# The setup stage taken out of a hybrid decoder step: inputs normed and turned inside the first retention head, sample projections through the page rings

**Profile.** The page is one execution under the profiler, slowest core; times in us unless marked ns, Lnnn a source line. Parts: engine busy times, 40 slices in busy tenths (PEclk is TensorE's granted clock), DMA queues, the critical chain, the costliest instruction groups (busy, mean ns, idle before and its releaser), DMA issues. The chain is left out here.

```text
span 1782.9 us, 28358 instructions
## 1 busy us (share of the span) xinstructions
PE 1593.1 (89%) x8308; PEld 1183.9 (66%) x8308; DVE 1015.0 (57%) x1819; ACT 653.8 (37%) x1819; POOL 1013.8 (57%) x1927
## 2 busy tenths in 40 slices
PE   5868899989989996899999999999998997599999
PEld 1236667666666764677777778777786774476886
DVE  2459876568487533565655677445667665235421
ACT  2232232232232321355654565545554465210100
POOL 4649867668587434885547877555688555200000
PEclk9989999999999998999999999999999998799999
DMA  8665677876767655663447543375346405344341
GB/s 296 226 203 174 214 240 229 258 250 226 254 213 242 222 167 200 214 219 113 147 150 242 183 161 124 125 249 176 125 151 213 157 24 185 95 157 142 120 140 61
DMA packets 188058, 324.88 MB, mean 182 GB/s; under 512 B 17441, under 2 KB 84138, under 8 KB 179698
## 3 DMA queue, kind: packets, MB, share of 16 engines
q1 hardware_dynamic: 137970, 205.55, 36.1%
q10 hardware_dynamic: 46864, 109.10, 17.5%
q0 software_dynamic: 3072, 8.43, 1.2%
HBM read 278.48 MB, written 44.53 MB: 181 GB/s over the span
## 5 line engine op out<-in xcount | busy, mean ns | idle before, releaser
L597 POOL TENSOR_TENSOR s_ring<-s_ring,s_q_row 128x1024 f32<-128x1024 f32 x128 | 306.7, 2410 | 116.4 <-DVE s_h_lo L1002 57.3
L1103 PE MATMUL s_z<-g_w_hi,s_h_hi 128*128 128x512 f32 x512 | 221.5, 433 | 23.9 <-DVE g_w_lo L1007 12.4
L1639 PE MATMUL s_z<-g_w_hi,g_h_tile 128*128 128x512 f32 x512 | 222.5, 435 | 20.8 <-PEq L779 10.3
L1388 ACT ACTIVATE s_p<-s_sc,s_neg_max 128x1024 f32<-128x1024 f32 (+4 forms) x192 | 167.7, 877 | 129.0 <-DVE s_neg_max L1563 99.3
L1105 PE MATMUL s_z<-g_w_hi,s_h_lo 128*128 128x512 f32 x512 | 205.2, 401 | 0.0
L1641 PE MATMUL s_z<-g_w_hi,g_h_tile 128*128 128x512 f32 x512 | 203.8, 398 | 0.0
L1104 PE MATMUL s_z<-g_w_lo,s_h_hi 128*128 128x512 f32 x512 | 203.5, 397 | 0.0
L1640 PE MATMUL s_z<-g_w_lo,g_h_tile 128*128 128x512 f32 x512 | 202.8, 396 | 0.0
L604 DVE TENSOR_REDUCE s_scores<-s_ring 128x16 f32<-128x1024 f32 x128 | 151.4, 1211 | 12.0 <-POOL s_ring L597 11.4
L1688 PE MATMUL s_o<-s_v,s_aT 128*128 128x128 f32 x1088 | 153.0, 281 | 5.3 <-ACT s_aT L1369 5.3
L1563 DVE TENSOR_REDUCE s_unit_min<-s_sc 128x1 f32<-128x1024 f32 (+7 forms) x128 | 122.6, 985 | 42.2 <-PE s_sc L1705 30.8
(11 more groups left out here) (239 smaller groups left out, 3287.5 us busy)
## 6 DMA issues: line engine op xcount, KB each, us to landing
s_ring<-in_cache_k SPq DMA_DIRECT2D x256, 256.0 KB, 3.4
s_ring<-in_cache_v SPq DMA_DIRECT2D x256, 256.0 KB, 3.3
g_h_tile<-h_split_scratch ACTq DMA_DIRECT2D x64, 1024.0 KB, 5.4
w_raw<-in_w_in SPq DMA_DIRECT2D x8, 2048.0 KB, 10.1
x_in<-in_x_prompt SPq DMA_DIRECT2D x16, 512.0 KB, 6.8
s_table<-c_rope_ret ACTq DMA_DIRECT2D x64, 128.0 KB, 3.7
s_w_raw<-in_w_in ACTq DMA_DIRECT2D x32, 256.0 KB, 4.1
u_scratch<-s_gate POOLq DMA_DIRECT2D x32, 256.0 KB, 3.7
```

The lines of the kernel that those rows point to most:

```text
L597: pool.tensor_tensor(slot[:], slot[:], bc(R.q_row[:].unsqueeze(1), [P, 2, 512]), ALU.mult).then_inc(R.keys_times_q, 1)
L1103: pe.matmul(b[:], hi[:, c, :], g.w_hi[:, wc, :], start=(wc == 0), stop=False)
L1388: act.activation(dst, score_bank[e % 2][:, 0:w], ACT.Exp, bias=neg_max[a % 2][:, m:m + 1], scale=-1.0, accum_out=sums[a % 2][:, m, u:u + 1 ...
L1639: pe.matmul(z_bank[:], hi, g.w_hi[:, c, :], start=(c == 0), stop=False)
```

**Timings so far.**

- median of 3 runs: 1782.7 us (1777.9 to 1784.32)
- the profiled execution's own time: 1784.63 us
- its span: 1782.9 us
- busy TensorE, VectorE, ScalarE, GpSimd: 1593.1, 1015.0, 653.8, 1013.8 us
- moved by DMA: 324.88 MB, mean 182 GB/s

**Computes.**

```python
h = rms_norm(x, norm_g)                        # x: prompt 2048 x 1024, sample 8 x 1024
z = h @ w_in                                   # 1024 x 4096: ret q,k,v,gate | diff q,k,v,gate, 512 columns each
# group A, retention, 4 heads of 128: rotary on q and k, chunks of 128 rows, a state of 128 x 128 per head
# group B, differential attention, 4 heads: RMS norm and rotary on q and k, two softmax maps of 64 dims,
#   a = softmax(s1) - lam * softmax(s2);  o = a @ v
#   a sample attends to 4096 cached keys and values, in 32 pages of 128 found by page_table, and to its own
u = concat(rms_norm(o_ret) * silu(ret_gate), rms_norm(o_diff) * (1 - lam_init) * silu(diff_gate))
y = x + u @ w_out
# outputs: y, the new k and v (prompt and sample), the new retention states (prompt and samples)
```

**Change tried.** The setup stage is gone. x comes in a ring of four tiles in retention's head 0: ScalarE squares and scales a tile by its rstd (from GpSimd), TensorE turns it in two halves, and VectorE copies each half into `g.hT` with the gain `norm_g`, now held per partition. The sample rows are one such tile, the third. Head 0's weights are loaded and split at the start of the retention stage like those of the other heads. The eight groups of `w_in` for the samples come as quarter groups (256 KB, one entry) through the rings of cached pages, and are multiplied on TensorE in four column groups of 128 columns, into the bank that the rows of samples use: the group of q (4) in retention's first two slots, the other seven in attention, in slots 0 to 57. The retention ring has 6 entries instead of 7, and the plans of the cached rows move. q of the samples is normed and rotated in retention, k in the final stage, where the sample steps begin two slots later. The constants are loaded in retention too. The diff, cut to its core:

```diff
...
-def setup_stage(nc, io, g):
-    with ExitStack() as ctx:
...
+            self.order += [("w", n, i) for n, i in self.weights.get(s, [])]
...
+    if kind == "w":
+        ring_free(sp, R, n)
+        at = 512 * R.groups[r]
+        for i in range(2):
+            c = 2 * j + i
+            sp.dma_start(R.ring[n % R.depth][:, i, :], io["w_in"][0, c * P:(c + 1) * P, at:at + 512]
+                         ).then_inc(R.ring_loaded[n % R.depth], 16)
+        return
...
+def row_weights_pe(pe, g, R, s):
+    for n, i in R.weights.get(s, []):
+        if i == 0:
+            done = len([own for own in R.own if own + 1 <= s])
+            if done:
+                pe.wait_ge(R.row_dve, ROW_DVE * done)
+            if n >= 1:
+                pe.wait_ge(R.z_taken, n)
+        R.wait_loaded(pe, ("w", n, i))
+        slot = R.slot(("w", n, i))
+        for x in range(2):
+            c = 2 * i + x
+            for j in range(COLS):
+                last = pe.matmul(R.row_bank[CW * j:CW * j + NS, 0:P], g.hsT[:, c, :], slot[:, x, j * P:(j + 1) * P],
+                                 start=(c == 0), stop=(c == DC - 1))
+        last.then_inc(R.weights_used, 1)
...
-RET_VALUES = [1, 1, 1, 1, 1, 1, 2]
-RET_PLAN = [(spread(0, [2, 3, 3, 2, 3, 3]), 5, spread(10, RET_VALUES))] + [
-    (spread(end - 11, [2, 1, 2, 2, 2, 1, 1, 1, 1, 1, 0, 2]), end, spread(end + 5, RET_VALUES))
-    for end in (17, 29, 41, 53)]
+RET_VALUES = [1, 1, 1, 1, 2, 2]
+RET_PLAN = [(spread(4, [2, 2, 2, 3, 2, 3, 2]), 10, spread(15, RET_VALUES))] + [
+    (spread(end - 10, [2, 1, 2, 2, 2, 1, 1, 1, 1, 1, 2]), end, spread(end + 5, RET_VALUES))
+    for end in (21, 32, 43, 54)]
+RET_GROUPS = [(4, spread(0, [2, 2]))]
...
+DIFF_GROUPS = [
+    (0, [0, 0, 1, 2]), (1, [3, 3, 4, 5]), (2, [6, 6, 7, 8]),
+    (3, [25, 26, 27, 28]), (5, [30, 31, 32, 33]),
+    (6, [49, 50, 51, 52]), (7, [54, 55, 56, 57]),
+]
+DIFF_ROWS = Rows(5, 3, DIFF_PLAN, SLOTS, DIFF_GROUPS)
...
-RET_ROWS = Rows(0, 7, RET_PLAN, RET_SLOTS)
+RET_ROWS = Rows(0, 6, RET_PLAN, RET_SLOTS, RET_GROUPS)
+XRING = 4
...
+            load_x(0)
+            sp.dma_start(g.ident[:], io["c_ident"]).then_inc(ident_loaded, 16)
+            sp.dma_start(norm_gT[:], io["norm_g"].rearrange("a (c p) -> p (a c)", p=P),
+                         allow_slow_non_contiguous=True).then_inc(gain_loaded, 16)
+            load_x(1)
+            load_x(2)
+            sent = 0
+            while sent < DC // 2:
+                row_load(sp, io, g, R, sent)
+                sent += 1
+            load_x(3)
...
+            def square_x(n):
+                act.wait_ge(x_loaded[n % XRING], 16 * (n // XRING + 1))
+                if n:
+                    act.wait_ge(x_squared, n)
+                act.activation(x_junk[0:rows[n], :], x_in[n % XRING][0:rows[n], :], ACT.Square, scale=D ** -0.5,
+                               accum_out=x_ms[0:rows[n], n:n + 1]).then_inc(x_squared, 1)
+
+            def scale_x(n):
+                act.wait_ge(x_rstd_ready, X_BATCH[n] + 1)
+                at = x_in[n % XRING][0:rows[n], :]
+                act.activation(at, at, ACT.Copy, scale=x_rstd[0:rows[n], n:n + 1]).then_inc(x_scaled, 1)
...
+            for c in range(DC):
+                load_weights(0, c)
             for s in range(TABLES - 1):
                 load_table(s)
+            for n in range(3):
+                square_x(n)
+            scale_x(0)
+            for c in range(2):
+                split_w(0, c)
             for n in range(2):
                 split_h(n)
+            for c in range(2, DC):
+                split_w(0, c)
+            scale_x(1)
+            scale_x(2)
+            square_x(3)
...
+            def norm_x(b):
+                lo, hi = X_BATCHES[b]
+                pool.wait_ge(x_squared, hi + 1)
+                part = slice(0, rows[lo])
+                ms, y = x_ms[part, lo:hi + 1], x_rstd[part, lo:hi + 1]
+                t, h = x_t[part, 0:hi + 1 - lo], x_h[part, 0:hi + 1 - lo]
+                if lo == hi:
+                    chain.link(pool.tensor_scalar(ms, ms, EPS, None, ALU.add))
+                    rsqrt_steps(pool, chain, y, ms, t, h)
+                else:
+                    chain.link(pool.tensor_tensor(ms, ms, bc(g.pool_c[:, C_EPS:C_EPS + 1], [P, 2]), ALU.add))
+                    rsqrt_in_loop(pool, chain, g, y, ms, t, h)
+                pool.sem_inc(x_rstd_ready, 1)
...
+            def keep_x(n, half):
+                dve.wait_ge(x_turned, X_TURN[n, half] + 1)
+                if n == X_SAMPLE:
+                    dve.tensor_tensor(g.hsT[:], bank["x"][:, 0:DC * NS].rearrange("p (c r) -> p c r", c=DC),
+                                      bc(norm_gT[:].unsqueeze(2), [P, DC, NS]), ALU.mult).then_inc(x_kept, 1)
+                else:
+                    dve.tensor_tensor(half_of_h(g, 2 * tile_of(n) + half),
+                                      bank["x"][:].rearrange("p (c x) -> p c x", c=4),
+                                      bc(norm_gT[:, 4 * half:4 * half + 4].unsqueeze(2), [P, 4, P]), ALU.mult
+                                      ).then_inc(x_kept, 1)
...
+            def turn_x(n, half):
+                i = X_TURN[n, half]
+                pe.wait_ge(x_scaled, n + 1)
+                if i >= 1:
+                    pe.wait_ge(x_kept, i)
+                r = rows[n]
+                chunks = range(DC) if n == X_SAMPLE else range(4 * half, 4 * half + 4)
+                for at, c in enumerate(chunks):
+                    last = pe.transpose(bank["x"][:, at * r:(at + 1) * r], x_in[n % XRING][0:r, c * P:(c + 1) * P],
+                                        g.ident[0:r, 0:r])
+                last.then_inc(x_turned, 1)
...
+            pe.wait_ge(ident_loaded, 16)
+            turn_x(0, 0)
+            turn_x(0, 1)
             for s in range(RET_SLOTS):
                 c = s - RET_LAG
                 if s < TILES:
                     products(s, range(0, 2))
+                if s == 0:
+                    turn_x(1, 0)
+                elif s + 3 < X_TILES:
+                    turn_x(s + 3, 0)
                 if is_block(c):
                     turn(c)
                 if s < TILES:
                     products(s, range(2, 4))
+                if s == 0:
+                    turn_x(1, 1)
                 if is_block(c):
                     inner(c)
                 if s < TILES:
                     products(s, range(4, 6))
+                if s == 0:
+                    turn_x(X_SAMPLE, 0)
+                    pe.wait_ge(bank_zeroed, 1)
+                elif s + 3 < X_TILES:
+                    turn_x(s + 3, 1)
+                row_weights_pe(pe, g, R, s - 1)
                 row_values_pe(pe, R, s - 1)
                 row_steps_pe(pe, g, R, s - 1)
                 if is_block(c):
                     outputs(c)
                 if s < TILES:
                     products(s, range(6, 8))
+                if s == 0:
+                    turn_x(3, 0)
+                    turn_x(3, 1)
+                    pe.wait_ge(x_kept, X_TURN[X_SAMPLE, 0] + 1)
...
+            def take_group(s):
+                for n, at in enumerate(R.group_ends):
+                    if s == at + 1:
+                        act.wait_ge(R.weights_used, DC // 2 * (n + 1))
+                        if n >= 1:
+                            act.wait_ge(R.z_stored, 16 * COLS * n)
+                        act.copy(zg[:], R.row_bank[:, 0:P]).then_inc(R.z_taken, 1)
...
                     turn_k(a + 1, c)
+                row_weights_pe(pe, g, R, s)
                 row_values_pe(pe, R, s)
                 row_steps_pe(pe, g, R, s)
...
-AT_QUERY = 2
-AT_STATES = 6
+AT_KEYS = 2
+AT_QUERY = 5
+AT_STATES = 8
...
-def build(nc, io, stages=(1, 2, 3, 4)):
+def build(nc, io, stages=(2, 3, 4)):
...
```

More of the change, by code:

```diff
@@ L519, with __init__ @@
 class Rows:
-    def __init__(self, first, depth, plan, slots):
+    def __init__(self, first, depth, plan, slots, groups):
         self.first, self.depth, self.count = first, depth, len(plan)
+        self.groups = [grp for grp, _ in groups]
+        self.weights = {}
+        for n, (_, at) in enumerate(groups):
+            for i in range(DC // 2):
+                self.weights.setdefault(at[i], []).append((n, i))
+        self.group_ends = [at[-1] for _, at in groups]
         self.ends = [end for _, end, _ in plan]
@@ L538, in __init__ @@
         self.at = {e: n for n, e in enumerate(self.order)}
-        assert len(self.order) == 2 * NPAIR * self.count
+        assert len(self.order) == 2 * NPAIR * self.count + DC // 2 * len(groups)
     def tensors(self, nc, ctx, tag):
@@ L566, in wait_loaded, with ring_free @@
         eng.wait_ge(self.ring_loaded[self.at[e] % self.depth], 32 * (self.at[e] // self.depth + 1))
+def ring_free(sp, R, n):
+    if n >= R.depth:
+        before, rb, jb = R.order[n - R.depth]
+        if before == "k":
+            sp.wait_ge(R.keys_used, NPAIR * rb + jb + 1)
+        elif before == "v":
+            sp.wait_ge(R.values_used, NPAIR // 2 * rb + jb // 2 + 1)
```

(227 more changed lines are left out.)

368 lines of the change are left out of this document (76 added, 292 removed).

**After the run.** Run time went up by 4.0%.

The changed kernel takes 1849.9 us, the median of four runs (1846.3 to 1854.1), against 1781.9 us before (1777.9 to 1784.3). The ratio is 1.0395, with a 95% interval of 1.0369 to 1.0422. It was forecast to be 36 us faster, and it is 68 us slower.

The account below looks back on a forecast made before the run. TensorE was taken to bound the kernel wherever the change acts, except in its first stretch. Terms: 123.5 - 20 - 10 - 20 - 35 - 2 = 36 us less, so 1746 us, range 1715 to 1775.

Parts of the forecast that it names:

- The stage that goes: Setup, before the first retention product: 123.5 us removed, replaced by a start-up of 20 us to the first product.
- Head 0, the step that failed first: Retention's head 0: 20 us in all for turns (17 us of TensorE), copies and rsqrt chains, against about five fewer key products.
- the ring of x to get ahead: Start-up, after the first product: 10 us more until the ring of x tiles is ahead.
- Heads 1 to 3, which the forecast left out: Retention's heads 1 to 3: no term in the prediction's sum, so 0 us of change.
- Attention: Differential attention: seven groups of sample products, 448 records, should take 25 to 45 us, nearly all on the path; 35 taken.
- The slower side: Attention: TensorE waits 3 us at each of 28 weight steps for a three-entry ring, 84 us, giving 1830 us; slower 0.07.

**Why the prediction was wrong.**

The main cause of the measured outcome: what setup's removal saved, 93.7 us, was paid back in the retention stage, 126 us in all, mostly because x tiles and cached pages came late there: they shared one load queue, and the ring of the pages had become smaller and its plan tighter. About three quarters of these 126 us (32 us in head 0, 37 us by the ring, 23 us by the plan) go back to that: with the late x tiles taken off the shared queue the kernel took 1820.2 us instead of 1849.9, with one more ring entry 1818.4, with both 1784.5; and the new plan of the rows alone made the kernel before the change 24.8 us slower. The other costs, the added work in head 0 (34 us) and the sample products in attention (38 us), came at about the sizes that were forecast, the second in part by luck.

Point by point:

- **The stage that goes.** Its 123.3 us went, and the first product came at 29.6 us where 20 us had been estimated from the small steps of before. The estimate was 10 us short: the first turn waited until 23.6 us for the scaled tile of x. That tile's load was issued at 0.74 us, but ScalarE first issued the eleven loads of weights and tables that stand ahead in its own order, until 16.4 us, and began its first square at 17.7 us. No run moves these loads, so what they cost is not tested. The first products then stood 0.43 us apart, where 0.23 us is their pace later on; the granted clock of that stretch is 1.00, and the cause stays open.

- **Head 0, the step that failed first.** The forecast sized this term by the busy time of VectorE and GpSimd and gave it 20 us, and 10 us more for the ring of x to get ahead; it had no term for an engine that stands still in its order. The head grew by 66.1 us. About half of it (32.3 us, the head's gain when the late x tiles were issued from ScalarE's queue) is a matter of order. SyncE issues x tiles and cached pages in one order. Ahead of the first late tile stood 17.2 us of waiting for the samples' q, whose store is in the same order, and ten key loads that took 10.0 us to issue; ahead of the later ones stood waits for a free ring entry (of the 71.9 us in this head 44.0 us lie before the last x tile), which VectorE frees only when it has summed a pair of keys. ScalarE waits for the late tiles at its squares (46.2 us in four waits), a few items behind such a square stands the copy of q and k that TensorE needs, and TensorE idles 40.2 us. GpSimd and VectorE wait for ScalarE too (43.8 and 36.6 us), so the keys are summed later, and the next tile is late again. VectorE and GpSimd were busy 117 and 122 of the head's 197 us, so neither was short of time. With the late x tiles issued from ScalarE's queue, TensorE's 40.2 us became 1.5 us, and SyncE's ring waits fell from 71.9 to 37.7 us. The other 34 us of the head agree with the forecast's 30; they are net of the 6.4 us by which the new plan of the rows alone shortened this head.

- **Heads 1 to 3, which the forecast left out.** It had said nothing of them, and they grew by 51.4 us, with 8.2 us more on the way to attention. The diff shows why: a ring of 6 for 7, a cached row every 11 slots for 12, and its values in 6 slots for 7. The forecast read these lines only for head 0, as fewer key products there, and put heads 1 to 3 at nothing. TensorE's waits for pages of values went from none to 35.3 us there, GpSimd's for keys from 17.8 to 83.0 us. The 17.8 us already held a warning, for they came with the ring of seven at its old pace. One entry more in the changed kernel gave back 28.5 us in these heads and the 8.2 us behind them; the plan alone, in the kernel before, cost 26.8 us in these heads, of which head 0 gave 6.4 us back.

- **Attention.** Forecast 35 us, measured 37.6 us. The mechanism was right in part: TensorE's busy time grew by 25.2 us, 19.2 us of them the sample products. These were cheaper than the range of 25 to 45 us that the forecast gave from products of 512 columns, and 12.4 us of idle time came beside them, which the forecast did not have. That the sum came so near is luck. TensorE's waits for ScalarE's copies of the turned attention weights grew from 23.5 to 30.9 us there; no run here takes the idle time further apart.

- **The slower side.** The prediction had named waits of TensorE at the ring of three in attention, 3 us at each of 28 steps. They were 1.7 us in all. The waits that decided stood in the other stage, whose ring had been made smaller, and whose load queue had got a second kind of work.

- **The clock, as a multiplier.** TensorE's granted clock fell from 0.99 to 0.86 in head 0, and was 0.94 there with the x tiles on the other queue. After the wait of 11.7 us at 83 us, TensorE ran at 0.50 of its speed (1.2 GHz) for a stretch of 4.4 us, and then again at 0.98:

```profile
83.30:95.00 11.70, 0.04 (x1) 0.00 (x0) 0.29 (x1) 2.18 (x7) 3.56 (x6) 0.64 0.77 250
95.50:99.90 4.40, 4.40 (x16) 3.71 (x16) 2.09 (x4) 0.02 (x1) 3.52 (x13) 0.50 0.00 1
100.20:103.00 2.80, 2.80 (x14) 2.19 (x13) 2.48 (x4) 1.01 (x3) 2.80 (x2) 0.98 0.00 0
```

So a wait costs more than its length, about 2 us more for this one: 4.4 us at half the pace for what takes 2.2 us at the full one. Heads 1 to 3 show the same in sum: with six entries TensorE was busy 402.4 us there at a granted clock of 0.92, with seven entries 387.8 us at 0.95 for the same work. About half of the 28.5 us that the entry gave back is this.

With the late x tiles on ScalarE's queue and the ring of seven together the kernel took 1784.5 us, 0.4% above the 1774.4 us of before on the same chip (interval 0.2% to 0.6%). The forecast gain of 36 us is not there even then. Of the 46 us that it lacks, the traces show 10 us at the start, 24 us in heads 1 to 3, about what the plan alone costs there, some 4 us in head 0 (164.8 us, 34 more than before, for 30) and 7 us in attention (42 us more than before, for 35).

**What to carry to other kernels.**

When a load joins a queue, ask what the load ahead of it in that queue waits for, and which engine, in its written order, then stands still behind the load with other work to hand on; engine busy times show none of this. A change that takes buffer space from a ring, or tightens its plan, acts wherever the ring is used, and the waits for that ring before the change tell how near to its limit it was. Work moved out of a stage where TensorE idles into a stage that TensorE bounds gains only as far as it fills idle time there.

**What the runs showed of the hardware.**

The Trainium skill's page "DMA: Bandwidth & Descriptors" says (section "Issuing engines are not separate DMA queues") that starting transfers from several engines saves only the sequencer's time to start them, which is usually small. Here it was not small: with the late x tiles started from ScalarE instead of SyncE, head 0 took 165.1 us instead of 197.4 us, and the kernel 1820.2 us instead of 1849.9 us. The measurement decides. The same page of the Trainium skill says, in its section "Anatomy of one DMA — SWDGE (gpsimd) path", that a wait on a semaphore is done on the issuing sequencer, ahead of the transfer. The trace agrees for SyncE: its waits for freed ring entries lasted up to 11.7 us in head 0, while a transfer took 3.3 us (a page of keys) to 4.0 us (an x tile) from issue to landing, by the median.

The sample products, eight columns of weights wide, passed faster once they were placed in four column groups: 32 records with 128 columns in 1.06 us, 0.033 us each. Before the change the same products, in one column group, took 7.03 us for 16 records with 512 columns, so 0.11 us for 128 columns. The Trainium skill's page "TensorEngine Tiling (Array Packing)", section "Theoretical Speedup", gives up to four times for a small dimension of 32 or less; the trace agrees, with 3.3 times.
